# Strassen form from the third gate/up pair of each feed-forward

## The edit

The Strassen form begins with the third pair (`PLAIN = 2`), so two pairs are plain and 20 are in Strassen form. In the first Strassen pair the product of A12 with B21 comes third instead of sixth (`FIRST_ROLES` gives the order of the blocks), and its second product waits for the T groups one by one. VectorE and ScalarE make the T groups and the first S sums in another order during pairs 0 and 1, and the high half of the gated tile of pair 1 (`hid_high`) is made after two of the new pair's snapshots. `SLOT_OF` orders the slots by a table. The diff, cut to its core:

```diff
-PLAIN = 3
+PLAIN = 2
...
-    SLOT0, RAW0 = (2, 4), (0, 1)
+    SLOT_OF, RAW0 = ((0, 1, 2, 3, 6, 4, 5), (4, 5, 6, 0, 1, 2, 3)), (0, 1)
+    FIRST_ROLES = (0, 1, 5, 2, 3, 4, 6)
...
 # TensorE
-        def product(fi, b, out, block, first):
+        def product(fi, b, out, block, first, groups=None):
...
             for kk in range(KQ):
+                if groups is not None:
+                    pe.wait_ge(t_ready, groups + kk + 1)
...
             if p == PLAIN:
                 pe.wait_ge(silu_done, fi * N_PAIR + p)
-                pe.wait_ge(t_ready, 6 * fi + KQ)
...
+                product(fi, b + 1, z_bank, t3, True, 6 * fi)
+                if cols is not None:
+                    duo_cols(cols)
+                product(fi, b + 2, w_bank, b21, True)
...
+            m = b + int(p == PLAIN)
             pe.wait_ge(snap, 4 * n + 1)
-            product(fi, b + 2, x, t2, False)
+            product(fi, m + 2, x, t2, False)
             pe.wait_ge(snap, 4 * n + 2)
-            product(fi, b + 3, z_bank, t4, False)
+            product(fi, m + 3, z_bank, t4, False)
...
 # ScalarE, plain_pair
             if p == 0:
                 t_high(fi, 0)
-            if p == 1:
-                t_high(fi, 2)
-            if p == 2:
-                t_high(fi, 3)
+                blk(fi, b + 7)
+                hid_high(fi, p)
+                blk(fi, b + 8)
+                return
+            t_high(fi, 2)
+            blk(fi, b + 5)
+            blk(fi, b + 6)
+            t_high(fi, 3)
+            t1_high(fi)
             blk(fi, b + 7)
...
 # VectorE, plain_pair
             if p == 0:
                 t_sums(fi, 0)
+                gated_pair(fi, p)
+                t_low(fi, 0)
+                blk(fi, b + 7)
+                t_sums(fi, 1)
+                hid_low(fi, p)
+                t_low(fi, 1)
+                blk(fi, b + 8)
+                return
+            first_sum(fi, b + 4)
+            t_sums(fi, 2)
+            second_sum(fi, b + 4)
+            t_low(fi, 2)
+            blk(fi, b + 5)
+            t_sums(fi, 3)
+            third_sum(fi, b + 4)
+            gated_pair(fi, p)
+            t_low(fi, 3)
+            blk(fi, b + 6)
+            blk(fi, b + 7)
+            t1_low(fi)
+
+        def wino_pair(fi, p, cols):
+
+            b, n, m = BLK_PAIR[p], wino_before(fi, p), int(p == PLAIN)
+            if m:
+                blk(fi, b + 4)
+                blk(fi, b + 5)
+                hid_low(fi, p - 1)
+                blk(fi, b + 6)
+            blk(fi, b + 7)
...
```

More of the change, by code:

```diff
@@ L436, in trunk_program @@
         for j in range(4 if p < PLAIN else SLOTS):
-            BLOCK[b + j] = ("plain" if p < PLAIN else "wino", p, j)
+            BLOCK[b + j] = ("plain" if p < PLAIN else "wino", p, FIRST_ROLES[j] if p == PLAIN else j)
     for part, b in enumerate(BLK_DOWN):
@@ L458, in slot_of @@
     def slot_of(fi, b, lo, cols):
-        return slots[(b + SLOT0[fi]) % SLOTS][:, lo * WB:lo * WB + cols]
+        return slots[SLOT_OF[fi][b % SLOTS]][:, lo * WB:lo * WB + cols]
     def source_of(fi, b):
@@ L1099, in wino_pair @@
                 pe.wait_ge(silu_done, fi * N_PAIR + p)
-                pe.wait_ge(t_ready, 6 * fi + KQ)
-            elif PART_OF[p] != PART_OF[p - 1]:
-                pe.wait_ge(down_used, (fi * len(PARTS) + PART_OF[p]) * KD)
-            else:
[L1104 to L1107, removed]
+                product(fi, b + 1, z_bank, t3, True, 6 * fi)
+                if cols is not None:
+                    duo_cols(cols)
+                product(fi, b + 2, w_bank, b21, True)
+            else:
+                if PART_OF[p] != PART_OF[p - 1]:
+                    pe.wait_ge(down_used, (fi * len(PARTS) + PART_OF[p]) * KD)
+                else:
+                    pe.wait_ge(c_sum, 3 * n)
+                product(fi, b + 1, z_bank, t3, True)
+            m = b + int(p == PLAIN)
             pe.wait_ge(snap, 4 * n + 1)
-            product(fi, b + 2, x, t2, False)
+            product(fi, m + 2, x, t2, False)
             pe.wait_ge(snap, 4 * n + 2)
-            product(fi, b + 3, z_bank, t4, False)
+            product(fi, m + 3, z_bank, t4, False)
             pe.wait_ge(snap, 4 * n + 3)
@@ L1114, in wino_pair @@
                 pe.wait_ge(t_ready, 6 * fi + KQ + 2)
-            product(fi, b + 4, x, t1, False)
-            product(fi, b + 5, w_bank, b21, True)
+            product(fi, m + 4, x, t1, False)
+            if p > PLAIN:
+                product(fi, b + 5, w_bank, b21, True)
             pe.wait_ge(snap, 4 * n + 4)
@@ L1729, in plain_pair @@
                 t_high(fi, 0)
-            if p == 1:
-                t_high(fi, 2)
-            if p == 2:
-                t_high(fi, 3)
-            blk(fi, b + 7)
[L1735 to L1741, removed]
+                blk(fi, b + 7)
[7 more added lines that the diff above has]
+            t1_high(fi)
+            blk(fi, b + 7)
         def wino_pair(fi, p):
-            b, n = BLK_PAIR[p], wino_before(fi, p)
+            b, n, m = BLK_PAIR[p], wino_before(fi, p), int(p == PLAIN)
             x = x_bank[p % 2]
@@ L1751, in wino_pair @@
             snapshot("s0", x, 1)
-            blk(fi, b + 7)
+            blk(fi, b + (4 if m else 7))
             snapshot("p7", z_bank, 2)
-            blk(fi, b + 8)
-            snapshot("s1", x, 3)
+            if m:
+                hid_high(fi, p - 1)
+                blk(fi, b + 5)
+                blk(fi, b + 6)
+            else:
+                blk(fi, b + 8)
+            snapshot("s1", x, 3 + m)
+            if m:
+                blk(fi, b + 7)
+                blk(fi, b + 8)
             blk(fi, b + 9)
             blk(fi, b + 10)
-            snapshot("s2", x, 5)
+            snapshot("s2", x, 5 + m)
             blk(fi, b + 11)
@@ L2105, in s_add, with first_sum, second_sum, third_sum @@
             V.tensor_tensor(out=out, in0=in0, in1=in1, op=op).then_inc(s_sum, 1)
+        def first_sum(fi, b):
+            w = raw[raw_of(fi, job_of(b))]
+            dve.wait_ge(raw_in[raw_of(fi, job_of(b))], raw_count(fi, job_of(b)))
+            if wino_before(fi, BLOCK[b][1]):
+                dve.wait_ge(blk_lo, last_low[4])
+            s_add(s1w[:, :], w[:, 2 * WB:3 * WB], w[:, 3 * WB:4 * WB], ALU.add)
+        def second_sum(fi, b):
+            w = raw[raw_of(fi, job_of(b))]
+            dve.wait_ge(s_sum, 4 * wino_before(fi, BLOCK[b][1]) + 1)
+            s_add(w[:, 2 * WB:3 * WB], w[:, 0:WB], w[:, 2 * WB:3 * WB], ALU.subtract)
+        def third_sum(fi, b):
+            n = wino_before(fi, BLOCK[b][1])
+            if n:
+                dve.wait_ge(blk_lo, last_low[2])
+            dve.wait_ge(s_sum, 4 * n + 2)
+            s_add(s2w[:, :], s1w[:, :], raw[raw_of(fi, job_of(b))][:, 0:WB], ALU.subtract)
         def first_sums(fi, b):
-            if b not in BLOCK or BLOCK[b][0] != "wino" or BLOCK[b][2] or (fi, b) in summed:
+            if b not in BLOCK or BLOCK[b][0] != "wino" or BLOCK[b][2] or BLOCK[b][1] == PLAIN or (fi, b) in summed:
                 return
             summed.add((fi, b))
[L2112 to L2120, removed]
+            first_sum(fi, b)
+            second_sum(fi, b)
         summed, last_low = set(), {}
@@ L2131, in blk @@
                 first_sums(fi, b)
[L2132 to L2136, removed]
+                if j == 1 and p > PLAIN:
+                    third_sum(fi, b)
                 if j == 3:
@@ L2277, in t_sums @@
             a, b, n = hn_f(kk), hn_f(kk + KQ), 3 * (KQ * fi + kk)
+            if kk >= 2:
+                dve.wait_ge(t_ready, 6 * fi + kk - 1)
             V.tensor_tensor(out=t1_f(kk), in0=half_of(a, 1), in1=half_of(a, 0), op=ALU.subtract).then_inc(t_sum, 1)
@@ L2307, in hid_low, with gated_pair, plain_pair @@
                             ).then_inc(hid_ready, 1)
-        def plain_pair(fi, p, cols):
+        def gated_pair(fi, p):
+            dve.wait_ge(blk_done, fi * NB + BLK_PAIR[p] + 4)
+            dve.wait_ge(silu_done, fi * N_PAIR + p + 1)
+            V.tensor_tensor(out=split2(hidp[:, :]), in0=split2(silg[:, :]), in1=halves(acc[1]), op=ALU.mult
+                            ).then_inc(hidp_done, 1)
+        def plain_pair(fi, p):
             b = BLK_PAIR[p]
@@ L2313, in plain_pair @@
                 t_sums(fi, 0)
-            if p == 1:
+                gated_pair(fi, p)
+                t_low(fi, 0)
+                blk(fi, b + 7)
                 t_sums(fi, 1)
+                hid_low(fi, p)
                 t_low(fi, 1)
[L2317 to L2321, removed]
-                blk(fi, b + 8)
[L2323 to L2326, removed]
+                blk(fi, b + 8)
+                return
[12 more added lines that the diff above has]
+        def wino_pair(fi, p, cols):
+            b, n, m = BLK_PAIR[p], wino_before(fi, p), int(p == PLAIN)
+            if m:
+                blk(fi, b + 4)
+                blk(fi, b + 5)
+                hid_low(fi, p - 1)
+                blk(fi, b + 6)
+            blk(fi, b + 7)
```

(10 more changed lines are left out.)

## What the kernel has to compute

```python
def swiglu(h, w1, w2):
    g, u = jnp.split(h @ w1, 2, axis=-1)
    return (jax.nn.silu(g) * u) @ w2
...
        hn = modulate(rmsnorm(x, norm_g[l, 0]), sh1, sc1)
        x = x + 0.5 * g1[:, None, :] * swiglu(hn, ffn_w1[l, 0], ffn_w2[l, 0])
```

## Where the time went without the edit

| | before |
|---|---|
| time, median of 3 | 1444.37 us (1443.72 to 1444.69) |
| profiled execution: its time / its span | 1445.51 us / 1443.9 us |
| PE busy | 1422.3 us, 99% of the span, 10202 matmuls |
| DVE busy | 1014.5 us, 70% |
| ACT busy | 663.6 us, 46% |
| chain that ended last | PE 92%, DVE 3%, DMA 2% |

### One profiled run, no edit

One profiled execution on the slowest core, in us unless ns is written; L12 is line 12 of the kernel. 1 busy time (PEld: TensorE's weight loads), 2 busy tenths in 40 slices (PEclk: granted clock), 3 DMA queues, 4 the chain that ended last, 5 costly groups with the idle time before them and its releaser, 6 DMA issues.

```text
span 1443.9 us, 25671 instructions
## 1 busy us (share of the span) xinstructions
PE 1422.3 (99%) x10202; PEld 1372.2 (95%) x10202; DVE 1014.5 (70%) x1742; ACT 663.6 (46%) x1186; POOL 71.5 (5%) x121
## 2 busy tenths in 40 slices
PE   7999999999999999999999999999999999999998
PEld 6899999999999999999789999998999999999997
DVE  5767677676776776667886567557767676767776
ACT  5543525253435444666825453226425253444354
POOL 3100000000000130000100000004000000000001
PEclk9999999999999999999999999999999999999999
DMA  9752434444344612231362222444324233231222
GB/s 319 213 187 61 159 105 146 117 147 147 110 139 132 184 30 74 74 93 54 98 187 77 67 73 63 133 143 122 110 56 143 67 88 88 71 105 52 81 74 74
DMA packets 219564, 161.02 MB, mean 112 GB/s; under 512 B 6858, under 2 KB 204678, under 8 KB 219458
## 3 DMA queue, kind: packets, MB, share of 16 engines
q1 hardware_dynamic: 217490, 153.89, 35.7%
q0 software_dynamic: 1696, 5.56, 1.3%
q10 hardware_dynamic: 272, 0.10, 0.0%
HBM read 151.50 MB, written 8.03 MB: 110 GB/s over the span
## 4 chain that ended last, share of the span: by engine, by line
PE 92%; DVE 3%; DMA 2%; ACT 1%; POOL 1%; issue 1%; SPq 0%; DVEq 0%; ACTq 0%; POOLq 0%
PE acc L864 25%; PE acc L1196 19%; PE pC L1087 18%; PE acc L1087 14%; PE acc L1075 4%; PE pB L986 2%; PE acc L1145 2%; PE pC L1336 1%; DMA ada_raw<-in_w_ada 1%; DMA raw<-in_ffn_w 1%; PE pB L945 1%; PE pB L1321 1%; PE pC L1471 1%; PE pC L1355 1%; PE acc L881 0%
## 5 line engine op out<-in xcount | busy, mean ns | idle before, releaser
L1569 ACT ACTIVATE slot<-raw 128x512 fp32r<-128x512 f32 (+1 forms) x310 | 189.7, 616 | 239.4 <-PE acc L1196 137.8
L2142 DVE TENSOR_TENSOR slot<-raw,slot 128x512 fp32r<-128x512 f32 (+1 forms) x310 | 208.6, 677 | 53.8 <-ACT slot L1569 51.3
L1196 PE MATMUL acc<-hid_hi,slot 128*128 128x320 f32 x1240 | 238.5, 310 | 0.0
L1087 PE MATMUL pC<-hn_hi,slot 128*128 128x320 f32 x912 | 216.3, 309 | 0.0
L1196 PEld LDWEIGHTS acc<-hid_hi,slot 128*128 128x128 f32 x1240 | 195.1, 188 | 2.9 <-issue 2.1
L864 PE MATMUL acc<-hn_hi,whi 128*128 128x320 f32 x672 | 161.5, 322 | 0.0
L1087 PEld LDWEIGHTS pC<-hn_hi,slot 128*128 128x128 f32 x912 | 156.2, 188 | 2.5 <-issue 2.5
L864 PE MATMUL acc<-hn_hi,wlo 128*128 128x320 f32 x672 | 153.5, 310 | 0.0
L864 PE MATMUL acc<-hn_lo,whi 128*128 128x320 f32 x672 | 153.5, 310 | 0.0
L1087 PE MATMUL acc<-tT,slot 128*128 128x320 f32 x912 | 146.3, 309 | 0.0
L1196 PE MATMUL acc<-hid_lo,slot 128*128 128x320 f32 x620 | 142.0, 308 | 0.0
(11 more groups left out here) (389 smaller groups left out, 2404.3 us busy)
## 6 DMA issues: line engine op xcount, KB each, us to landing
raw<-in_ffn_w SPq DMA_DIRECT2D x86, 512.0 KB, 5.1
sraw<-in_w_ada SPq DMA_DIRECT2D x26, 1024.0 KB, 7.2
wraw<-in_w_in SPq DMA_DIRECT2D x36, 512.0 KB, 3.6
raw<-in_ffn_w SPq DMA_DIRECT2D x16, 1024.0 KB, 5.0
ada_raw<-in_w_ada SPq DMA_DIRECT2D x8, 1024.0 KB, 11.0
wraw<-in_w_out SPq DMA_DIRECT2D x16, 512.0 KB, 4.2
raw<-in_ffn_w SPq DMA_DIRECT2D x8, 768.0 KB, 4.4
sraw<-in_w_ada_final SPq DMA_DIRECT2D x6, 1024.0 KB, 7.5
```

Of the source, the lines that this page charges most:

```text
L1087: last = mm(out, w[:, kk * P:(kk + 1) * P], a, start=(first and kk == 0 and t == 0), stop=(kk == KQ - 1 and t == 2), skip_group_check=not ...
L1196: last = mm(a[h], w[t // 2][:, k, :], (hid_hi, hid_lo)[t % 2][:, k * TOK + h * HALF:k * TOK + (h + 1) * HALF], start=(k == 0 and t == 0), ...
L1569: A(slot_as(fi, b, 0), source_of(fi, b), ACT.Copy).then_inc(blk_hi, 1)
L2142: V.tensor_tensor(out=slot_as(fi, b, 1), in0=source_of(fi, b), in1=slot_as(fi, b, 0).bitcast(F32), op=ALU.subtract).then_inc(blk_lo, 1)
```

## A guess before measuring

TensorE was taken as the limit where the change acts: 3.5 us saved over both feed-forwards, less 1.3 us of stalls, gave 2.2 us, so about 1442.1 us, range 1440.4 to 1444.2.

## Timing with the edit

The edit hardly moved the run time (+0.34%).

The changed kernel is slower: 1448.72 us, median of 9 runs (1447.25 to 1452.15), against 1444.38 us (1442.82 to 1446.45); the ratio is 1.0034, 95% interval 1.0026 to 1.0043. In a later series on one chip it took 1449.86 us (1448.69 to 1451.54) at the ratio 1.0034 (1.0022 to 1.0046).

The account below looks back on a forecast made before the run.

Parts of the forecast that it names:

- The saving: Each feed-forward: one more pair in Strassen form takes 12 x 0.147 = 1.76 us off TensorE's path, 3.5 us in all.
- The wait for the last T group: Second feed-forward, product of A12: activation sums wanted at 1022.3 us, ready near 1023.1 us, a stall of 0.85 us.
- From there VectorE has about 12.5 us of work for the 12.4 us of the pair, so it should just keep up: Second feed-forward, first Strassen pair after the stall: VectorE's 12.5 us of work was to fit the pair's 12.4 us.
- The conditioning rows of the first feed-forward: Before its Strassen pair they give TensorE 1.93 us of other work, hiding nearly all lateness; 0.1 to 0.4 us left.
- The strongest way to slower: VectorE's backlog does not drain, every later block of the new Strassen pair comes late, ending near 1448 us; slower: chance 0.12.

## Looking back

### Why the prediction was wrong

It said 1442.1 us, range 1440.4 to 1444.2; measured were 1448.72 us, against 1444.38 us before.

The main cause is VectorE's backlog, in two parts: waits that only moved when either of two orders was changed, and clock that TensorE loses behind them. With one plain pair less VectorE is busy 19.35 of the 20 us from 1020 to 1040 in the second feed-forward (16.78 before). TensorE waits for VectorE directly or through ScalarE, and the stretch from pair 1's first matmul to the second down tile grows from 46.52 to 48.58 us. At the pitch of before, with the saved 1.76 us, it would be 44.76 us; some 3.8 us are lost in two waits: 1.05 us idle for VectorE's last group of activation sums, 2.35 us idle for ScalarE's copy of a result bank, and at each some 0.16 us that the recorded idle time leaves out. Putting that copy, the snapshot, ahead of the blocks that wait for VectorE left the stretch at 48.58 us, putting the product of A12 back to sixth place at 48.60 us. Cutting VectorE's low parts of 3 blocks brought 47.16 us, of 7 blocks 45.99 us, with nothing else moved; with 7 blocks cut the kernel took 1444.33 us, beside 1443.30 us for the kernel before (ratio 1.0002, where the changed kernel had 1.0034).

The second part: where TensorE stood idle for 2.4 us before the pair's last product, the granted clock fell to half behind it, in both feed-forwards of a second trace of the changed kernel (0.53 of full speed over 79.5 to 83.0 us, 0.51 over 1035.0 to 1038.5 us). In the second one this cost 1.54 us (50.12 against 48.58 us without it), in the first some 1.4 us. With the waits filled by useless matmuls the kernel took 1447.56 instead of 1449.86 us, though the useful matmuls behind the waits started at the same times. So idleness, not only waiting, is paid. The page "TensorE: Matmul & The Clock Gate" of the Trainium skill, Part 1, says that the clock has a throttled and a full state and that recent activity decides between them; the trace agrees: the rows show 0.51 and 0.53 in the slow stretches and 1.00 beside them, and the fall right behind a wait.

Point by point:

- The saving, 12 matmuls at 0.147 us, 1.76 us per feed-forward: no run measured it by itself, but the 24 matmuls are gone (10202 to 10178) and the pitch is unchanged.
- The wait for the last T group in the second feed-forward, forecast at 0.85 us with low parts ready near 1023.1 us: close, 1.05 us, ready at 1023.49 us.
- "From there VectorE has about 12.5 us of work for the 12.4 us of the pair, so it should just keep up": this is the step that failed. The account closed at the end of the pair and took all of VectorE's work as due by then. But the next pair's weight sums fall due inside this pair, and VectorE made the third of them, `s2w`, only at 1031.56 us. ScalarE waited for it until 1032.27 us, with the snapshot behind it in its queue, and TensorE 2.35 us for the snapshot. The forecast had no term for that wait at all. The diff shows what makes it visible: it takes away the product that stood between the one that the snapshot copies and the one that needs the copy.
- The conditioning rows of the first feed-forward were to hide nearly all of the lateness, with 0.1 to 0.4 us left: wrong. They hide the wait for the T group, but the snapshot's wait was 1.26 us in one trace and 2.44 us in the other. The smaller one belongs to the trace in which pair 1 began 1.6 us later, after a stretch of half clock at 43 to 46 us (0.50 of full speed), which the other trace of the same kernel has not (1.00).
- The clock had no term either; it is some 2.3 us by the run with the waits filled.
- The strongest way to slower was named as a backlog that does not drain, ending near 1448 us. There was a backlog, but it was held for the unlikely case, at a chance of 0.12. It cost waits at two points, the T group and one snapshot, not at every later block, and the total came out near by luck, from a different sum: waits and lost clock together.

What stays open: how often the half clock follows a wait of this length (it did in the second trace, not in the second feed-forward of the first), and why the kernel with 7 low parts cut is no faster than the one before, though its two stretches are 1.4 us shorter in the trace.

### What to carry to other kernels

Before a change takes work from the busiest engine, look at the second busiest in that stretch alone, not over the span: VectorE was 70% busy over the span, but 84% (16.78 of 20 us) here, and the change both shortened the stretch and added to VectorE's work. Count that work up to each thing that another engine waits for, with the next stage's work that is queued ahead of it, and not up to the end of the stage. When moving a wait leaves a stretch as long as it was, the wait's place was not the cause; and one long idle time can cost more than the same time in small pieces, as the snapshot put ahead showed (1446.42 against 1449.86 us, with the second feed-forward's stretch at 48.58 us in one and 50.12 us in the other).

### What the runs showed of the hardware

An idle time of TensorE as short as 2.35 us was followed by a stretch at half granted clock (0.51 of full speed over 1035.0 to 1038.5 us) in one execution and by none in another of the same kernel (1.00 over 1034.0 to 1037.5 us). In the executions traced with shorter waits in the first Strassen pair (up to 1.7 us), or with the same waits filled, none followed them. At half clock a matmul of 320 columns, with its weight load, started every 0.27 us (two in 0.54 us) instead of every 0.147 us.
